# Mixing, norms and gate of the first two token tiles moved from the output stage into attention

## Chip, cores and metric

The kernel runs on one core of one Trainium2 chip. The metric is the device time of one execution in microseconds. Three executions of the kernel before took 4513.93, 4527.63 and 4528.14 us, median 4527.63. A trace was taken of one more, which took 4494.11 us; its span, from the first to the last instruction, is 4492.0 us, and 2.1 us lie around it.

## What is computed

Two blocks follow one another on 1024 tokens of width 1024. The change lies in the first block, which has two layers. In each layer three branches (a gated delta rule, attention, a recurrent "rwkv" branch) are computed from one projection, and then mixed, gated and projected out. What matters here is the end of a layer, and within the branches their last norms:

```
# end of gdn_branch: sum of both directions, RMS norm per head of 64
o = rms_norm(bidir_merge(o), norm_g)                      # 6 heads -> 384 columns
# mla_branch: softmax(q k^T) v per block of 128 queries   # 6 heads -> 384 columns
# end of rwkv7_branch: sum of both directions, norm per head of 64, bonus added
y = ((y - mean) * lax.rsqrt(var + RWKV_LN_EPS)).reshape(b, l, RWKV_W) * ln_g + ln_b   # 4 heads -> 256 columns
return y + bonus.reshape(b, l, RWKV_W)
# end of the layer
mix = jnp.concatenate([y_gdn, y_mla, y_rwkv], axis=-1)    # 1024 columns
mix = mix * jax.nn.silu(cols['gate'])
x = x + mix @ w_out[layer]
```

The norms of the gated delta branch and of the rwkv branch depend on neither each other nor attention; only the columns 384 to 767 of the mix come from attention.

## The kernel before, in words

Everything is in 32-bit floating point. The first block is a loop over two layers, and each layer is a row of stages. A stage is one block of five instruction streams, one for each engine, each in the order written by hand; engines wait for each other on semaphores. At the end of a stage all engines meet at a barrier, so no instruction of a stage starts before the stage ahead has ended on every engine. The last three stages of a layer are the ones that matter.

*mla_up* (lines 2180 to 2408) norms and projects queries, keys and values. Its SyncE also loads, early, what the output stage needs first: the two directions of the gated delta output (`gi0`), the two directions and the bonus of rwkv (`ri0`), the gate (`gate0`), all for the first 256 tokens, and the output weights (`wo`).

*attend* (line 2410 on) goes through 48 tile heads: 8 tiles of 128 query tokens, 6 heads each, number j. For each j, TensorE computes a 128 x 1024 score tile (`scores`, line 2419) into one of two pairs of PSUM banks. VectorE takes the row maximum (`top`, line 2488) and multiplies it by the negative scale; ScalarE takes the exponential with the sum of each row (`expo`, line 2472); TensorE turns the eight 128 x 128 pieces (`turn`, line 2430) into two PSUM banks, of which VectorE copies one (`turned`, line 2497) and ScalarE the other (line 2479). For every two heads, a group g, TensorE multiplies with the values (`weigh`, line 2441), VectorE copies the result (`weighed`, line 2505), TensorE turns it back (`back`, line 2447), and VectorE scales it by the reciprocal of the sums into `om` (`scale`, line 2513). TensorE's order within a group is: turn the even head, weigh the group before, scores two heads on, turn the odd head, turn back, scores two heads on. VectorE's order for head j is: copy of head j, then the copy or the scaling of the group before, then the maximum of head j + 2. A turning waits for both copies of the head before it, since there is one pair of banks for it. SyncE stores each finished token tile to `mla_hbm`.

*out* (line 2567 on) handles four pairs of token tiles, p = 0 to 3. `mixed(p)` on VectorE (line 2650) adds the directions, takes squares, sums and means, applies the scales, the gains and the bonus, and multiplies with the gate; `silu(p)` and `scales(p)` on ScalarE (lines 2612 and 2617) make the gate and the reciprocal roots, as Ln followed by Exp. ScalarE holds the table of one of these functions at a time: Silu, Ln and Exp each stand behind a table load in its stream. TensorE then turns the eight pieces of one token tile (`turn`, line 2722), ScalarE copies them (line 2630), TensorE projects (line 2732: 8 pieces, 2 halves of 512 columns), and VectorE adds the sum to the residual (line 2702). The written orders are:

```
TensorE: turn 0, turn 1, then for t = 0..7: project t, turn t + 2
VectorE: mixed 0, mixed 1, summed 0, mixed 2, summed 1, summed 2, mixed 3, summed 3..7
ScalarE: silu 0, scales 0, copies 0, silu 1, scales 1, copies 1, silu 2, copies 2, scales 2, ...
SyncE:   mla rows of pair 0, branches 1, residual 0, residual 1, branches 2 (waits for mix 0), store 0, store 1, ...
```

`branches(p)` are the loads of pair p: two of `gi`, three of `ri`, the gate, the mla rows. All go through SyncE's one queue.

Of the kernel before, what the change touches and what calls it, by code (L numbers as in the profile page):

```python
# [29 lines left out]
P = 128  # L30
# [104 lines left out]
def build(nc, io, values):  # L135
    with ExitStack() as ctx:
# [198 lines left out]
        with nc.Fori(0, DEPTH) as L:  # L335
# [1833 lines left out]
            gate0 = sbuf(early, "gate_in0", [P, 2, DM])  # L2169

# [3 lines left out]
            with ExitStack() as st:  # L2174
# [3 lines left out]
                with ExitStack() as st2:  # L2178
# [6 lines left out]
                    cn = sbuf(st2, "cn", [P, NT, QR + KVR])  # L2185
                    cT = sbuf(st2, "cT", [P, 2, 3, P])
                    qk = sbuf(st2, "qk", [P, 2, 2 * MH, QK])
                    tr = sbuf(st2, "tr", [P, 2, 2, MH, ROPE])
# [205 lines left out]
                with ExitStack() as st2:  # L2394
# [11 lines left out]

                    begin("attend")
                    with nc.Block() as block:
# [57 lines left out]
                        def _(act):  # L2466
                            def expo(j):
                                s = j % 2
                                act.wait_ge(*VEC[f"nm{j}"])
                                if j >= 2:  # L2470
                                    act.wait_ge(*PE[f"t{j - 2}_1"])
                                act.activation(pr[:, s, :].rearrange("p (b n) -> p b n", b=2), ps[:, SCORES + 2 * s:SCORES + 2 * s + 2, :], FN.Exp,  # L2472
                                               bias=nm[:, j:j + 1], scale=SC, accum_out=den[:, j:j + 1]).then_inc(*ACT(f"p{j}"))
                            expo(0)
                            for j in range(NU):
                                act.wait_ge(*PE[f"t{j}_1"])
# [7 lines left out]
                        def _(vec):  # L2484
# [22 lines left out]
                            def scale(g):  # L2507
# [3 lines left out]
                                if t >= 2 and h == 0:  # L2511
# [3 lines left out]
                                                  ALU.mult).then_inc(*VEC(f"o{g}"))  # L2515
                            top(0)
# [25 lines left out]
            with ExitStack() as st:  # L2542
# [4 lines left out]
                mix = sbuf(st, "mix", [P, 2, 2, DM])  # L2547
                mT = sbuf(st, "mT", [P, 2, KD, P])
                xt = sbuf(st, "x_t", [P, 4, DM])
                s = sbuf(st, "s_sum", [P, 2, GW])  # L2550
                y = sbuf(st, "y_sum", [P, 2, RW])
                sq = sbuf(st, "sq_o", [P, 2, GW])
                g_ss = sbuf(st, "g_ss", [P, 2 * GH])
                r_ss = sbuf(st, "r_ss", [P, 2 * RH])
                mean = sbuf(st, "mean", [P, 2 * RH])
                g_rs = sbuf(st, "g_rs", [P, 2 * GH])
                r_rs = sbuf(st, "r_rs", [P, 2 * RH])
                TURNED, SUM_AT = 0, 2

                def h64(ap):  # L2560

                    return ap.rearrange("p t (h n) -> p (t h) n", n=GD)
# [913 lines left out]
```

## Time and profile before

| what | us |
|---|---|
| profiled execution, its own time | 4494.11 |
| span of the trace | 4492.0 |
| median of the runs shown | 4527.63 |
| TensorE busy | 3923.5 (87%) |
| VectorE busy | 2121.6 (47%) |
| ScalarE busy | 1243.4 (28%) |
| attention, first layer, first scores to last scaling | 1072.66 to 1260.90 |
| output stage, first layer: first VectorE work, first transposes | 1264.17, 1278.47 |
| output stage, second layer: first VectorE work, first transposes | 2659.84, 2674.15 |

The trace is of one execution on the chip. Busy time counts from the start of an instruction to its modelled end. Matmuls in 32-bit floating point run in two passes, and each pass is an instruction of the trace, so a projection of one token tile is 32 of them. A matmul's end is modelled, so busy times of TensorE overlap slightly. The granted clock of TensorE is shown in the window views as a share: 1.00 is 2.4 GHz and 0.50 is 1.2 GHz.

### The profile page before, as it was taken

To read this page: it belongs to the slowest core of one execution; us is meant where nothing else is said; L and a number is where in the kernel's file an instruction comes from. 1 tells how busy PE (TensorE), PEld (TensorE's weight loads), DVE (VectorE), ACT (ScalarE), POOL (GpSimd) and SP (SyncE) were. 2 spreads that over 40 slices of the span, in tenths; PEclk is the share of its full clock that TensorE was granted. 3 is DMA by queue.
4 is the path that set the end of the run, shared out by engine and by line. 5 is a ranking of instruction groups with operands and counts; after the bars stand their busy time and mean duration, and the time that the engine had idled before them with its cause. 6 is when DMAs were issued, how large, how long until landed. Compare 5 with 4: busy or idle time off the path is not lost. (4 is left out here: it accounts for less than half of the span.)

```text
span 4492.0 us, 51000 instructions
## 1 busy us (share of the span) xinstructions
PE 3923.5 (87%) x20536; PEld 2480.8 (55%) x20536; DVE 2121.6 (47%) x3747; ACT 1243.4 (28%) x2063; POOL 276.1 (6%) x236
## 2 busy tenths in 40 slices
PE   6957898888987977798897988499999997999999
PEld 4436646675644546644775654267776675444443
DVE  2376256655561256346664662256666665200001
ACT  2233244424432143144433441311111111200003
POOL 0011000000000011010000000012222220000000
PEclk9978798989998988699889999699999998999999
DMA  4210212112033221111112022301111103111120
GB/s 147 107 58 29 75 30 79 41 34 81 10 137 114 105 66 31 52 46 49 48 54 93 8 89 94 112 29 40 41 38 41 40 24 119 37 41 38 38 84 38
DMA packets 264192, 273.62 MB, mean 61 GB/s; under 512 B 11712, under 2 KB 235072, under 8 KB 263888
## 3 DMA queue, kind: packets, MB, share of 16 engines
q1 hardware_dynamic: 263952, 270.29, 18.1%
q8 instruction: 166, 2.72, 0.3%
q14 instruction: 74, 0.61, 0.0%
HBM read 196.40 MB, written 78.05 MB: 61 GB/s over the span
## 5 line engine op out<-in xcount | busy, mean ns | idle before, releaser
L3270 PE MATMUL ps<-hT,wr 128*128 128x512 f32 x768 | 332.8, 595 | 16.4 <-DMA wr<-in_w_in 16.4
L3059 DVE SCALAR_TENSOR_TENSOR cv<-glu,params,cv 128x1024 f32<-128x1024 f32 x240 | 338.3, 1410 | 6.1
L1408 PE MATMUL ps<-hT,w_cols_g 128*128 128x512 f32 x576 | 254.6, 601 | 20.1 <-DMA w_cols_g<-in_w_in 20.1
L3270 PEld LDWEIGHTS ps<-hT,wr 128*128 128x128 f32 x768 | 146.6, 191 | 202.5 <-issue 184.5
L2732 PE MATMUL ps<-w_out,mT 128*128 128x512 f32 x512 | 223.2, 595 | 0.0
L3390 DVE TENSOR_TENSOR zs<-zs,ps 128x1024 f32<-128x1024 f32 x16 | 19.5, 1220 | 407.7 <-PE ps L3270 407.7
L494 PE MATMUL ps<-hT,w_cols 128*128 128x512 f32 x448 | 203.7, 615 | 0.0
L1408 PEld LDWEIGHTS ps<-hT,w_cols_g 128*128 128x128 f32 x576 | 110.9, 193 | 158.8 <-issue 136.6
L2419 PE MATMUL ps<-kT,qT 96*128 96x512 f32 x384 | 188.4, 614 | 4.1 <-PEq L156 4.1
L2488 DVE TENSOR_REDUCE mx<-ps 128x1 f32<-128x1024 f32 x96 | 117.5, 1224 | 103.7 <-PE ps L2419 103.7
L1642 PE MATMUL ps<-fw,fh 128*128 128x384 f32 x512 | 166.3, 487 | 0.0
L2732 PEld LDWEIGHTS ps<-w_out,mT 128*128 128x128 f32 x512 | 96.7, 191 | 116.5 <-issue 116.5
L494 PEld LDWEIGHTS ps<-hT,w_cols 128*128 128x128 f32 x448 | 88.1, 198 | 113.5 <-issue 113.4
L1642 PEld LDWEIGHTS ps<-fw,fh 128*128 128x128 f32 x512 | 96.7, 190 | 67.5 <-issue 2.0
L2881 PE MATMUL ps<-w_i,hT 128*128 128x128 f32 x1152 | 132.6, 275 | 0.0
L2881 PEld LDWEIGHTS ps<-w_i,hT 128*128 128x128 f32 x1152 | 130.6, 192 | 0.0
L3035 POOL TENSOR_TENSOR Sp<-Sp,Rp 128x520 f32<-128x520 f32 (+1 forms) x56 | 88.4, 1579 | 639.7 <-DVE W L3076 639.7
L886 PE MATMUL ps<-KR_w,rw 64*128 64x256 f32 x512 | 83.3, 458 | 46.4 <-POOL KR_w L1050 24.3
L2430 PEld LDWEIGHTS ps<-consts,pr 128*128 128x128 f32 x768 | 85.9, 141 | 68.7 <-ACT pr L2472 45.5
L992 PE MATMUL ps<-G_w,AT_w 128*128 128x32 f32 x128 | 28.1, 402 | 106.6 <-DVE G_w L1247 106.6
L2865 PE MATMUL ps<-hT,w_f 128*128 128x347 f32 x384 | 115.4, 460 | 6.6 <-DMA w_f<-in_w_in 6.6
L2872 PE MATMUL ps<-hT,w_q 128*128 128x512 f32 x256 | 111.9, 595 | 9.1 <-DVE attn L3084 9.1
(479 smaller groups left out, 7376.4 us busy)
## 6 DMA issues: line engine op xcount, KB each, us to landing
fh<-hT_hbm SPq DMA_DIRECT2D x32, 512.0 KB, 4.5
x<-x_hbm SPq DMA_DIRECT2D x25, 512.0 KB, 6.9
wr<-in_w_in SPq DMA_DIRECT2D x24, 512.0 KB, 3.8
w_cols_g<-in_w_in SPq DMA_DIRECT2D x18, 512.0 KB, 3.9
hT_hbm<-hT SPq DMA_DIRECT2D x2, 4096.0 KB, 12.0
kb_raw_w<-kb_hbm SPq DMA_DIRECT2D x32, 256.0 KB, 3.2
hT<-hT_hbm SPq DMA_DIRECT2D x2, 4096.0 KB, 13.7
gate_in<-gate_hbm SPq DMA_DIRECT2D x8, 1024.0 KB, 8.7
```

Of the source, the lines that this page charges most:

```text
L494: q = pe.matmul(ps[:, proj_bank(n, b), :], lhsT=wc[:, n % 3, k, :], rhs=hT[:, k, P + b * 512:P + (b + 1) * 512], start=(k == 0), stop=(k = ...
L1408: q = pe.matmul(ps[:, proj_bank(n, b), :], lhsT=wc[:, n % 3, k, :], rhs=hT[:, k, P + b * 512:P + (b + 1) * 512], start=(k == 0), stop=(k = ...
L1642: q = pe.matmul(ps[:, WB + n % 2, 0:FILL], lhsT=fh[:, n % 2, k, :], rhs=fw[:, k, :], start=(k == 0), stop=(k == KD - 1))
L2419: q = pe.matmul(ps[:, SCORES + 2 * (j % 2) + b, :], lhsT=qT[:, h, t * P:(t + 1) * P], rhs=kT[:, h, b * 512:(b + 1) * 512], start=True, sto ...
L2488: vec.tensor_reduce(mx[:, j:j + 1], ps[:, SCORES + 2 * s:SCORES + 2 * s + 2, :].rearrange("p b n -> p (b n)"), AX, ALU.max).then_inc(*VEC( ...
L2732: q = pe.matmul(ps[:, sum_bank(t, b), :], lhsT=mT[:, t % 2, k, :], rhs=wo[:, k, 512 * b:512 * (b + 1)], start=(k == 0), stop=(k == KD - 1))
L2865: q = pe.matmul(ps[:, BANK_X + b, 0:LONG], lhsT=wt[n][:, k, :], rhs=hT[:, k, T0 + b * LONG:T0 + (b + 1) * LONG], start=(k == 0), stop=(k = ...
L2872: q = pe.matmul(ps[:, bank + b, :], lhsT=wt[n][:, k, :], rhs=hT[:, k, P + b * 512:P + (b + 1) * 512], start=(k == 0), stop=(k == KD - 1))
L2881: q = pe.matmul(ps[:, BANK_X + b, (t % 3) * P:(t % 3 + 1) * P], lhsT=hT[:, k, t * P:(t + 1) * P], rhs=wt["i"][:, k, :], start=(k == 0), st ...
L3035: pool.tensor_tensor(S4[:, :, 0, :], S4[:, :, 0, :], R4[:, :, 1, (1 << k) - 1:1 << k].broadcast_to([P, n, 1 << k]), ALU.mult).then_inc(*PO ...
L3059: vec.scalar_tensor_tensor(out=cv[:, h % 2, :], in0=src, scalar=w, in1=cv[:, h % 2, :], op0=ALU.mult, op1=ALU.add).then_inc(*VEC(f"tap{h}_ ...
L3270: q = pe.matmul(ps[:, two_banks(j) + b, :], lhsT=wr[:, j % NW, k, :], rhs=x_in[:, k, b * HALF:(b + 1) * HALF], start=(k == 0), stop=(k == ...
```

## The change

Pair 0 of the output stage is worked on during attention. VectorE does one operation of it ahead of the copy of each of the heads 18 to 26 (`moments`, nine steps; step 5 is two operations) and 34 to 41 (`mixed`, eight steps). ScalarE does the SiLU of the gate ahead of its copy of head 22, and the Ln and Exp of the scales ahead of its copy of head 30. SyncE waits for the stores of token tiles 0 and 1 and loads their mla rows back within attention, ahead of the store of tile 2. In the output stage pair 0 disappears from VectorE and ScalarE; TensorE's transposes of tiles 0 and 1 wait for nothing; ScalarE copies tiles 0 and 1 first; the loads of pair 2 wait for no mix, as their buffers are free. So that the memory suffices, sums and squares are written over the loaded inputs (`s`, `y` and `sq` are views of `gi` and `ri`), the buffer `mix` lives from mla_up on, and three buffers of mla_up (`cn`, `cT`, `tr`) become views of it.

The diff, cut to its core:

```diff
+                    MOMENTS_AT, SILU_AT, SCALES_AT, MIXED_AT = 18, 22, 30, 34
@@ attend, ScalarE
+                            def silu():
+                                act.activation(gate0[:, :, :], gate0[:, :, :], FN.Silu).then_inc(*ACT("gate"))
+                            def scales():
+                                act.wait_ge(*VEC["gss"])
+                                act.activation(g_rs[:, :], g_ss[:, :], FN.Ln, bias=cst("eps"), scale=1.0 / GD).then_inc(*ACT("ln_g"))
...
                             for j in range(NU):
+                                if j == SILU_AT:
+                                    silu()
+                                if j == SCALES_AT:
+                                    scales()
                                 act.wait_ge(*PE[f"t{j}_1"])
@@ attend, VectorE
+                            def moments(n):
+                                s, sq, y = gi0[:, 0], gi0[:, 1], ri0[:, 0]
+                                if n == 0:
+                                    vec.tensor_tensor(s, s, gi0[:, 1], ALU.add).then_inc(*VEC("s"))
+                                elif n == 1:
+                                    vec.tensor_tensor(y, y, ri0[:, 1], ALU.add).then_inc(*VEC("y"))
...
+                            def mixed(n):
...
+                                elif n in (6, 7):
+                                    vec.wait_ge(*VEC["r4"])
+                                    vec.wait_ge(*VEC["g2_1"])
+                                    vec.wait_ge(*DMA["mla_in"])
+                                    vec.wait_ge(*ACT["gate"])
+                                    vec.tensor_tensor(m[:, n - 6, :], m[:, n - 6, :], gate0[:, n - 6, :], ALU.mult).then_inc(*VEC(f"mix{n - 6}"))
                             for j in range(NU):
+                                if MOMENTS_AT <= j < MOMENTS_AT + 9:
+                                    moments(j - MOMENTS_AT)
+                                if MIXED_AT <= j < MIXED_AT + 8:
+                                    mixed(j - MIXED_AT)
@@ attend, SyncE
+                                if t == 1:
+                                    sp.wait_ge(*DMA["o_out0"])
+                                    sp.wait_ge(*DMA["o_out1"])
+                                    sp.dma_start(mix[:, 0, :, GW:2 * GW], rows(mla_hbm[0:2 * P, :])).then_inc(*DMA("mla_in"))
@@ out, SyncE
-                            if p >= 2:
+                            if p >= 3:
                                 sp.wait_ge(*VEC[f"mix{p - 2}"])
-                        sp.dma_start(mix[:, 0, :, GW:2 * GW], rows(mla_hbm[0:2 * P, :])).then_inc(*DMA("mla_in0"))
@@ out, ScalarE
-                        silu(0)
-                        scales(0)
                         turned(0)
+                        turned(1)
                         silu(1)
                         scales(1)
-                        turned(1)
                         silu(2)
@@ out, VectorE
-                        mixed(0)
                         mixed(1)
@@ out, TensorE
-                            pe.wait_ge(*VEC[f"mix{t // 2}"])
+                            if t >= 2:
+                                pe.wait_ge(*VEC[f"mix{t // 2}"])
```

What stands where in the streams: first ScalarE in attention, at head 22; `pr` are the probabilities, `pT` the turned ones, `gate_in` the gate. Before:

```order
L2472 ACTIVATE pr,den<-ps,nm 128x1024
L2479 COPY pT<-ps 128x512
L2472 ACTIVATE pr,den<-ps,nm 128x1024
L2479 COPY pT<-ps 128x512
L2472 ACTIVATE pr,den<-ps,nm 128x1024
```

Now, from the exponential of head 22 to the copy of head 23:

```order
L2484 ACTIVATE pr,den<-ps,nm 128x1024
L2487 ACT_TABLE_LOAD
L2487 ACTIVATE gate_in<-gate_in 128x2048
L2508 COPY pT<-ps 128x512
L2484 ACT_TABLE_LOAD
L2484 ACTIVATE pr,den<-ps,nm 128x1024
L2508 COPY pT<-ps 128x512
```

Between the exponential and the copy of one head stand a table load and the SiLU, and ahead of the next exponential a second load. At head 30 the scales stand likewise, with two loads, two Ln and two Exp.

VectorE in attention, the heads 40 and 41 with the maxima ahead of them; `mx` and `nm` are the maximum and its scaled negative, `om` the output. Before:

```order
L2488 TENSOR_REDUCE mx<-ps 128x1
L2491 TENSOR_SCALAR nm<-mx 128x1
L2497 COPY pT<-ps 128x512
L2499 RECIPROCAL inv<-den 128x1
L2505 COPY oT<-ps 128x128
L2488 TENSOR_REDUCE mx<-ps 128x1
L2491 TENSOR_SCALAR nm<-mx 128x1
L2497 COPY pT<-ps 128x512
L2499 RECIPROCAL inv<-den 128x1
L2513 TENSOR_TENSOR om<-ps,inv 128x128
```

Now:

```order
L2517 TENSOR_REDUCE mx<-ps 128x1
L2520 TENSOR_SCALAR nm<-mx 128x1
L2599 TENSOR_TENSOR mix<-mix,gate_in 128x1024
L2526 COPY pT<-ps 128x512
L2528 RECIPROCAL inv<-den 128x1
L2534 COPY oT<-ps 128x128
L2517 TENSOR_REDUCE mx<-ps 128x1
L2520 TENSOR_SCALAR nm<-mx 128x1
L2599 TENSOR_TENSOR mix<-mix,gate_in 128x1024
L2526 COPY pT<-ps 128x512
L2528 RECIPROCAL inv<-den 128x1
L2542 TENSOR_TENSOR om<-ps,inv 128x128
```

The added operation stands between the maximum of the head after and the copy of the head itself: the maximum of an odd head stands ahead of the copy of an even one, and the other way round.

ScalarE at the start of the output stage; `mT` is the turned mix, `g_rs` and `r_rs` are the scales. Before:

```order
L2615 ACT_TABLE_LOAD
L2615 ACTIVATE gate_in<-gate_in 128x2048
L2619 ACT_TABLE_LOAD
L2619 ACTIVATE g_rs<-g_ss,consts 128x12
L2621 ACTIVATE r_rs<-r_ss,consts 128x8
L2623 ACT_TABLE_LOAD
L2623 ACTIVATE g_rs<-g_rs 128x12
L2625 ACTIVATE r_rs<-r_rs 128x8
L2630 COPY mT<-ps 128x512 x2
```

Now:

```order
L2708 COPY mT<-ps 128x512 x4
L2693 ACT_TABLE_LOAD
L2693 ACTIVATE gate_in<-gate_in 128x2048
L2697 ACT_TABLE_LOAD
L2697 ACTIVATE g_rs<-g_ss,consts 128x12
L2699 ACTIVATE r_rs<-r_ss,consts 128x8
L2701 ACT_TABLE_LOAD
L2701 ACTIVATE g_rs<-g_rs 128x12
```

The first SiLU of the stage is now that of pair 1, behind the four copies of tiles 0 and 1, and the scales of pair 1 follow it.

## Rows read from the trace of the kernel before

**Rows 1.** Window view, first layer's output stage until the first transposes (columns named)

```profile
core 0: us, PE busy (x) PEld busy (x) DVE busy (x) ACT busy (x) POOL busy (x), PEclk, DMA share, GB/s
1261.00:1278.40 17.40, 0.00 (x0) 0.00 (x0) 12.69 (x18) 6.67 (x8) 0.00 (x0) 0.59 0.79 287
```

**Rows 2.** Timeline, same stage: start, duration, engine, line, operation, idle before and releaser

```profile
1264.17 0.96 DVE L2656 TENSOR_TENSOR s_sum<-gi 128x768 f32<-128x768 f32 x1 [3.26 <-PEq L156]
...
1267.10 0.47 SPq L2579 DMA_DIRECT2D gate_in<-gate_hbm  x1
...
1269.61 0.69 DVE L2674 TENSOR_REDUCE r_ss<-sq_o 128x8 f32<-128x512 f32 x1
...
1272.19 0.96 DVE L2677 TENSOR_TENSOR s_sum<-s_sum,g_rs 128x768 f32<-128x768 f32 x1 [1.29 <-ACT g_rs L2623]
...
1276.13 2.29 DVE L2695 TENSOR_TENSOR mix<-mix,gate_in 128x2048 f32<-128x2048 f32 x1
...
1278.47 3.83 PE L2722 MATMUL ps<-consts,mix 128*128 128x128 f32 x16 [17.90 <-DVE mix L2695]
...
1282.38 1.91 ACT L2615 ACTIVATE gate_in<-gate_in 128x2048 f32<-128x2048 f32 x1
...
1284.31 1.28 ACT L2619 ACT_TABLE_LOAD   x1
...
1287.65 0.96 DVE L2677 TENSOR_TENSOR s_sum<-s_sum,g_rs 128x768 f32<-128x768 f32 x1 [2.60 <-ACT g_rs L2623]
...
1297.01 1.04 PE L2722 MATMUL ps<-consts,mix 128*128 128x128 f32 x8
```

**Rows 3.** Timeline, output stage of the second layer

```profile
2659.84 0.96 DVE L2656 TENSOR_TENSOR s_sum<-gi 128x768 f32<-128x768 f32 x1 [3.26 <-PEq L156]
...
2674.15 3.47 PE L2722 MATMUL ps<-consts,mix 128*128 128x128 f32 x16 [17.90 <-DVE mix L2695]
...
2691.19 1.04 PE L2722 MATMUL ps<-consts,mix 128*128 128x128 f32 x8
```

**Rows 4.** DMA issues between 1267.05 and 1267.6: count, KB each, us to landing

```profile
gate_in<-gate_hbm SPq DMA_DIRECT2D x1, 1024.0 KB, 8.7
ri<-rwkv_hbm SPq DMA_DIRECT2D x1, 256.0 KB, 5.9
```

**Rows 5.** Timeline of attention, first layer, one pair of heads

```profile
1150.87 1.23 DVE L2488 TENSOR_REDUCE mx<-ps 128x1 f32<-128x1024 f32 x1 [1.61 <-PE ps L2419]
...
1151.65 1.88 PE L2419 MATMUL ps<-kT,qT 96*128 96x512 f32 x4
...
1152.20 0.69 DVE L2497 COPY pT<-ps 128x512 f32<-128x512 f32 x1
...
1153.33 0.19 ACT L2472 ACTIVATION_READ_ACCUMULATOR pr<-ps,nm 128x1 f32 x1
1153.57 1.23 DVE L2488 TENSOR_REDUCE mx<-ps 128x1 f32<-128x1024 f32 x1 [0.41 <-PE ps L2419]
...
1153.57 1.09 PE L2430 MATMUL ps<-consts,pr 128*128 128x128 f32 x8
...
1154.70 0.59 ACT L2479 COPY pT<-ps 128x512 f32<-128x512 f32 x1 [1.18 <-PE ps L2430]
...
1155.18 1.12 ACT L2472 ACTIVATE pr<-ps,nm 128x1024 f32<-128x1024 f32 x1
...
1156.19 0.20 ACT L2472 ACTIVATION_READ_ACCUMULATOR pr<-ps,nm 128x1 f32 x1
...
1158.31 1.04 PE L2430 MATMUL ps<-consts,pr 128*128 128x128 f32 x8
```

**Rows 6.** Windows of 1 us, both layers, then one TensorE timeline row

```profile
1264.00:1265.00 1.00, 0.00 (x0) 0.00 (x0) 0.83 (x1) 0.87 (x1) 0.00 (x0) 0.50 0.00 0
1284.00:1285.00 1.00, 1.00 (x4) 0.33 (x3) 1.00 (x2) 0.98 (x2) 0.00 (x0) 0.76 0.99 328
2677.00:2678.00 1.00, 1.00 (x7) 0.76 (x6) 0.97 (x3) 1.00 (x1) 0.00 (x0) 0.94 1.05 386
...
4370.88 9.68 PE L3310 MATMUL ps<-hT,merged 128*128 128x512 f32 x22 [2.66 <-DVE merged L3396]
```

More of the change, by code:

```diff
@@ L2169, in build, with h64 @@
             gate0 = sbuf(early, "gate_in0", [P, 2, DM])
+            mix = sbuf(early, "mix", [P, 2, 2, DM])
+            g_ss = sbuf(early, "g_ss", [P, 2 * GH])
+            r_ss = sbuf(early, "r_ss", [P, 2 * RH])
+            mean = sbuf(early, "mean", [P, 2 * RH])
+            g_rs = sbuf(early, "g_rs", [P, 2 * GH])
+            r_rs = sbuf(early, "r_rs", [P, 2 * RH])
+            mflat = mix[:, :, :, :].rearrange("p a b n -> p (a b n)")
+            def h64(ap):
+                return ap.rearrange("p t (h n) -> p (t h) n", n=GD)
             def rows(ap):
@@ L2473, in expo @@
                                                bias=nm[:, j:j + 1], scale=SC, accum_out=den[:, j:j + 1]).then_inc(*ACT(f"p{j}"))
+                            def silu():
[3 more added lines that the diff above has]
+                                act.activation(g_rs[:, :], g_ss[:, :], FN.Ln, bias=cst("eps"), scale=1.0 / GD).then_inc(*ACT("ln_g"))
+                                act.wait_ge(*VEC["rss"])
+                                act.activation(r_rs[:, :], r_ss[:, :], FN.Ln, bias=cst("rw_eps"), scale=1.0 / RD).then_inc(*ACT("ln_r"))
+                                act.wait_ge(*ACT["ln_g"])
+                                act.activation(g_rs[:, :], g_rs[:, :], FN.Exp, scale=-0.5).then_inc(*ACT("g_rs"))
+                                act.wait_ge(*ACT["ln_r"])
+                                act.activation(r_rs[:, :], r_rs[:, :], FN.Exp, scale=-0.5).then_inc(*ACT("r_rs"))
                             expo(0)
                             for j in range(NU):
+                                if j == SILU_AT:
+                                    silu()
+                                if j == SCALES_AT:
+                                    scales()
                                 act.wait_ge(*PE[f"t{j}_1"])
@@ new lines, in mixed @@
+                            def mixed(n):
+                                s, y, m = gi0[:, 0], ri0[:, 0], mix[:, 0]
+                                if n == 0:
+                                    vec.wait_ge(*ACT["g_rs"])
+                                    vec.tensor_tensor(h64(s), h64(s), col(g_rs[:, :], GD), ALU.mult).then_inc(*VEC("g1"))
+                                elif n == 1:
+                                    vec.wait_ge(*ACT["r_rs"])
+                                    vec.tensor_tensor(h64(y), h64(y), col(r_rs[:, :], RD), ALU.mult).then_inc(*VEC("r1"))
+                                elif n in (2, 3):
+                                    vec.wait_ge(*VEC["g1"])
+                                    vec.tensor_tensor(m[:, n - 2, 0:GW].rearrange("p (h n) -> p h n", n=GD), s[:, n - 2, :].rearrange("p (h n) -> p h n", n=GD),
+                                                      rep(par("gdn_g"), GH), ALU.mult).then_inc(*VEC(f"g2_{n - 2}"))
+                                elif n == 4:
+                                    vec.wait_ge(*VEC["r1"])
+                                    vec.tensor_tensor(y, y, rep(par("ln_g"), 2), ALU.mult).then_inc(*VEC("r2"))
+                                elif n == 5:
+                                    vec.wait_ge(*VEC["r3"])
+                                    vec.wait_ge(*VEC["r2"])
+                                    vec.tensor_tensor(m[:, :, 2 * GW:], y, ri0[:, 2], ALU.add).then_inc(*VEC("r4"))
+                                elif n in (6, 7):
[4 more added lines that the diff above has]
+                                    vec.tensor_tensor(m[:, n - 6, :], m[:, n - 6, :], gate0[:, n - 6, :], ALU.mult).then_inc(*VEC(f"mix{n - 6}"))
```

74 lines of the change are left out of this document (42 added, 32 removed).

## The prediction

> **What bounds the kernel now.** I read the page's slices first: TensorE is busy nearly throughout, so only its holes can be won. Then the timeline of one hole, at the start of the output stage of the first layer. There the reader is to see that TensorE does nothing from 1261.0 to 1278.4 [rows 1], while VectorE and ScalarE prepare the first two token tiles: sums and moments from 1264.17, the scales ready for VectorE at 1272.19, the product with the gate ending at 1276.13 + 2.29 = 1278.42; only then the first transposes at 1278.47 [rows 2]. The out projections follow without a hole. The second layer has the same picture: block begins at 2659.84, tile 2's transposes at 2691.19 [rows 3]. Last I read two heads of attention [rows 5], since that is where the work goes: TensorE runs score matmuls until 1151.65 + 1.88 = 1153.53 and turns the next probabilities at 1153.57; the exponential that this turning waits for ended at 1153.33 + 0.19 = 1153.52. So attention is bound by TensorE and, with no slack, by the chain of maximum (DVE), exponential (ACT) and turning (PE) of every even head. The odd head has slack: its exponential ends at 1156.39, its turning starts at 1158.31.
>
> **Out stage, what goes.** Transposes of tiles 0 and 1 no longer wait. They can start when the block opens, 1264.2 instead of 1278.47, 14.3 us earlier. What is late next: after tile 0's projection TensorE must transpose tile 2, which needs the second pair's mixing, and that is now first in line and waits for its own loads. Before, those loads had 14 us of cover. Now:
> - The gate of pair 1 was issued at 1267.10 [rows 2] and took 8.7 us [rows 4], landing at 1275.8. The load of mla rows that stood ahead of it is gone: 128 x 768 numbers of four bytes, 0.39 MB, 1.2 us at the 328 GB/s that a microsecond full of transfers shows [rows 6]. From issue order alone it would gain only the issue's slot, some 0.4 us. Landing is between 1274.6 and 1275.4; I take 1274.6, as the transfers queue one behind the other.
> - ScalarE's order is copies, SiLU, then scales, so the scales wait for the gate though they don't need it: 1274.6 + 1.91 (SiLU [rows 2]) = 1276.5. From the table load for Ln at 1284.31 to the first scaling on VectorE at 1287.65 are 3.34 us [rows 2]: 1279.9. VectorE's moments are no limit: the whole part from 1264.17 to 1269.61 + 0.69 = 1270.30 is 6.1 us, and started with the last rwkv rows (issued just ahead of the gate, 5.9 us to landing [rows 4], less the same 1.2: about 1271.5) ends near 1277.6, before the second Ln.
> - From the first scaling to the end of the gate product: 1272.19 to 1278.42 = 6.23 us. Pair 1 is mixed at 1286.1, tile 2's transposes start at 1286.2.
> - TensorE's own work would be done earlier: from its first transposes to those of tile 2 it took 1297.01 - 1278.47 = 18.5 us in layer 1 and 2691.19 - 2674.15 = 17.0 in layer 2 [rows 2, 3]. From an opening at 1264.2 and 2659.9 that gives 1282.7 and 2676.9, so it waits some 3.5 us in layer 1 and, by the next lines, 4.9 in layer 2.
>
> Against 1297.01 before, layer 1 gains 10.8 us. Layer 2, with the same 22.0 us from block start: 2659.84 + 22.0 = 2681.8 against 2691.19, 9.3 us. Together 20.1. Behind this point all is shifted alike: pair 2 needs 14 us of VectorE and TensorE asks for it two projections (29 us) later; its loads no longer wait for mix 0, only stand behind the residual rows in the queue. SiLU of pair 2 stands ahead of the copies of tile 2 on ScalarE, but these are wanted only after tile 1's projection, 14 us on. The loads of pair 3 stand behind the store of tile 1, which shifts with TensorE.
>
> **Clock.** TensorE's granted clock is at 0.50 in the microsecond from 1264, after it had been idle since 1261 [rows 1, 6]. In layer 1, restarted at 1278.47, it came back within the microsecond from 1284; in layer 2, restarted at 2674.15, the microsecond from 2677 already has 0.94 [rows 3, 6]. So a restart runs 3 to 6 us at 1.2 instead of 2.4 GHz, which loses 1.5 to 3 us of dense matmul. The slow start at the block's opening costs nothing now, as the wait for pair 1 absorbs it; but that wait, 3 to 5 us, can itself drop the clock for tile 1's projection. A gap of 2.66 us ahead of 4370.88 did not drop it: the 22 passes behind it took 9.68 us [rows 6], 0.44 each, which is the full rate. I take 1.75 us per layer, 3.5 in all, bounds 0 and 6.
>
> **Attention, what is added.** In each layer 17 head tiles get VectorE work and two get ScalarE work; the order listing of the front shows where.
> - SiLU at head 22 (even): behind an exponential ending at 1153.52 come a table load of 1.28, SiLU 1.91, the copy of 0.59, a table load back of 1.28, the odd exponential with its accumulator (1155.18 to 1156.39 = 1.21): 1159.8, against a turning at 1158.31 [rows 2, 5]. TensorE waits 1.55 us.
> - Scales at head 30 (even): load, two Ln, load, two Exp took 3.4 us in the out stage (the 3.34 above and the end of the last Exp). 1153.52 + 3.4 + 0.59 + 1.21 = 1158.7: 0.45 us.
> - VectorE: an operation at an even head sits in the 1.6 us that VectorE idles before the maximum at 1150.87 and costs nothing. At an odd head it stands between the maximum of the even head and the copy at 1152.20, which ends 1152.89 and frees the bank for the turning at 1153.57: 0.68 us of room. Sizes are those of the out stage: about 0.69 for the 512-wide ones (hidden to within 0.05). Two are longer: the mean and the centring, two operations in one step at head 23, behind the SiLU's wait and so covered by it; and the second half of the gate product at head 41, half of 2.29 = 1.15, which pushes the turning by 0.45.
>
> Per layer 1.55 + 0.45 + 0.45 = 2.5 us, two layers 5.0. From below, nothing, if TensorE's queue covers it. From above, all of it in full: ScalarE 1.28 + 1.91 + 1.28 + 3.4 = 7.9, VectorE 13 (14.25 from 1264.17 to 1278.42 less the 1.29 of waiting that 1272.19 shows). I take 2.5, the value of the rows in which the work sits.
>
> The mla reload inside attention waits on SyncE for tiles 0 and 1's stores; behind it stand only later stores, wanted a whole token tile (188 us of attention by eight, 23 us) later. The waits added to VectorE and ScalarE look back at least four heads, 15 us: the scales made at head 30 are used from head 34 on, the gate of head 22 and the mla rows of the first twelve heads at head 40, and the Ln at head 30 reads sums of heads 22 and 25. Were one of them late, the copy of the turned probabilities behind it, and so TensorE's next turning, would wait; none is. The shared buffers of the up-projection move no instruction. All this costs nothing.
>
> **Sum.** -20.1 + 3.5 + 5.0 = -11.6 us on the profiled execution's 4494.1: 4482.5, 0.26% less. On the median of the runs shown, 4527.6, which is 0.7% above that execution, the same share gives 4516.
>
> **The rivals.**
> *Full gain.* The loads arrive sooner and pair 1 is mixed when tile 0's projection ends: 14.3 us in each layer, no clock loss, 28.6 - 5.0 = 23.6, median 4504. For it: no load waits for mix 0 any more. Against: pair 1's gate landed at 1275.8 before, and 11 us of ScalarE and VectorE work follow it.
> *The wait only changes its name.* The gate lands no earlier than before (+1.2 us per layer), both waits cost 3 us of clock, and the SiLU's gap in attention costs a clock drop of its own, 1.5 per layer: -20.1 + 2.4 + 6 + 5 + 3 = -3.7, median 4524, no change that can be told.
> *Slower.* If each VectorE operation delays the next maximum by its whole length, because the chain of maximum, exponential and turning has no slack, attention pays 13 + 2.0 us per layer: -20.1 + 3.5 + 30 = +13, median 4541. It decides once the operations cost more than 6 us per layer beyond ScalarE's 2.0. For it: the tie of 1153.52 and 1153.57. Against: the 1.61 and 0.41 us that VectorE idles before the two maxima.
> *Dearer table switches.* If a switch in the busy exponential stream costs twice the 1.28 us of the row, four per layer add 5.1 us: -11.6 + 10.2 = -1.4, median 4526. Against: in the out stage the load for Ln stands at 1284.31, 0.02 us behind the end of the SiLU at 1282.38 + 1.91 [rows 2]. The Trainium skill, "ScalarE: Activation LUTs", section "What ACT_TABLE_LOAD costs", speaks for this rival: it counts a drain of about 1.38 us beside the load's 1.28, 2.66 us for every switch, and by it the sum would be about -0.6 us. The duration of the load agrees with the trace, 1.28 us; the drain I don't find in these rows, so the sum goes by 1.28.
>
> **How the numbers follow.** Forecast as summed (-6 to -17) 0.55, full gain 0.10, the wait changes its name 0.20, dearer switches 0.05, slower 0.10. A measurement of this kernel can tell about 0.3%, 13.6 us, from no change. The forecast lies just inside: somewhat under half of its chance falls beyond -13.6, with the full gain 0.36; the rest of it and the two middle rivals are within, 0.56; slower by over 0.3% is part of its rival, 0.08. The likeliest case alone spans 4510 to 4522; the range, with the full gain at one end and the nearer part of the slower rival at the other, and the runs' own spread of 14 us, is 4500 to 4535.
>
> **What would show it.** In the profile after: TensorE's first transposes right at the opening of the out block; one wait of TensorE for mix of 3 to 5 us about 18 us later, ended by VectorE; the first scaling on VectorE some 15.8 us after the block opens; in attention one hole of about 1.5 us and one of 0.5 in TensorE, ended by the exponential. No wait at tile 2 would mean full gain; a longer time per head over heads 18 to 41 would prove the VectorE part wrong; a low clock over tile 1's projection would price the clock term.

## The result

| | us, median | runs | lowest to highest |
|---|---|---|---|
| kernel before | 4506.41 | 22 | 4488.34 to 4556.01 |
| changed kernel | 4490.97 | 22 | 4468.66 to 4525.33 |

The ratio is 0.9962, with a 95% interval from 0.9943 to 0.998: the change makes the kernel 0.38% faster, between 0.20 and 0.57%. Forecast was 0.26% faster, and that lies in the interval. The time itself, 4516 with a range from 4500 to 4535, was missed: 4490.97 lies below the range. Of the 25 us between 4516 and 4490.97, 21 are not the change's: the kernel before, given as 4527.6 from three runs, has a median of 4506.4 over 22, of which those three are a part.

### The profile page after: what moved, and what is told of

Its sections match the earlier page's. It is cut to its first block and busy times, and to the rows that moved or that the text cites. A ratio compares the mean times of both kernels' runs of the same rounds, so it can differ in the third digit from the quotient of the medians.

```text
span 4515.2 us, 51008 instructions
## 1 busy us (share of the span) xinstructions
PE 3970.3 (88%) x20536; PEld 2519.0 (56%) x20536; DVE 2120.4 (47%) x3749; ACT 1245.7 (28%) x2065; POOL 276.0 (6%) x236
```

## The profile after

The execution profiled after the change is one of the long ones (span 4515.2 us against 4492.0), so the two pages can't be compared as wholes. The stages that the change touches can. I measure attention from its first scores to the first load of the output stage, and the output stage from there to the end of the last projection:

| stage | before | after | difference |
|---|---|---|---|
| attention, layer 1 | 191.47 | 193.19 | +1.72 |
| output stage, layer 1 | 134.43 | 124.64 | -9.79 |
| attention, layer 2 | 191.28 | 192.75 | +1.47 |
| output stage, layer 2 | 132.94 | 125.78 | -7.16 |
| sum | 650.1 | 636.4 | -13.8 |

Timeline of the first layer's output stage, changed kernel (start, duration, engine, line, operation, idle before and what ended it):

```profile
1275.17 0.88 SPq L2656 DMA_DIRECT2D gi<-gdn_hbm  x2
1275.21 3.73 PE L2797 MATMUL ps<-consts,mix 128*128 128x128 f32 x16 [3.65 <-PEq L156]
...
1278.73 14.92 PE L2807 MATMUL ps<-w_out,mT 128*128 128x512 f32 x32
...
1282.30 0.69 DVE L2734 TENSOR_TENSOR ri<-ri 128x512 f32<-128x512 f32 x1 [1.94 <-DMA ri<-rwkv_hbm]
...
1284.94 1.91 ACT L2693 ACTIVATE gate_in<-gate_in 128x2048 f32<-128x2048 f32 x1 [4.08 <-DMA gate_in<-gate_hbm]
...
1290.22 0.96 DVE L2752 TENSOR_TENSOR gi<-gi,g_rs 128x768 f32<-128x768 f32 x1 [2.05 <-ACT g_rs L2701]
...
1294.16 2.29 DVE L2770 TENSOR_TENSOR mix<-mix,gate_in 128x2048 f32<-128x2048 f32 x1
...
1296.51 1.09 PE L2797 MATMUL ps<-consts,mix 128*128 128x128 f32 x8 [2.85 <-DVE mix L2770]
```

The first transposes stand 0.04 us behind the opening, where before they came 14.3 us later [rows 2]. Then TensorE waits 2.85 us for pair 1, whose gate landed 9.8 us after the opening and whose mixing ended 21.3 us after it. In the second layer the same wait is longer, and the projection behind it is slow:

```profile
2708.46 1.97 PE L2797 MATMUL ps<-consts,mix 128*128 128x128 f32 x8 [3.94 <-DVE mix L2770]
2710.22 15.97 PE L2807 MATMUL ps<-w_out,mT 128*128 128x512 f32 x32
```

The projection took 15.97 us instead of the 13.90 of an undisturbed one (15.60 in the first layer). The windows (PE busy, PEld, DVE, ACT, POOL, granted clock, DMA share, GB/s) say why, first layer and then second:

```profile
1295.00:1296.00 1.00, 0.00 (x0) 0.00 (x0) 1.00 (x1) 0.00 (x0) 0.00 (x0) 1.00 1.03 410
1298.00:1299.00 1.00, 1.00 (x3) 0.48 (x2) 1.00 (x2) 0.91 (x1) 0.00 (x0) 0.50 0.73 285
...
2707.00:2708.00 1.00, 0.00 (x0) 0.00 (x0) 1.00 (x1) 0.00 (x0) 0.00 (x0) 0.78 1.05 418
2713.00:2714.00 1.00, 1.00 (x2) 0.46 (x2) 0.97 (x3) 1.00 (x1) 0.00 (x0) 0.50 0.00 0
```

TensorE idled, the clock went from 2.4 to 1.2 GHz shortly after the restart (layer 1) or before it (layer 2), and tile 1's projection began at half rate.

In attention, ScalarE and TensorE at head 22 and behind, first layer:

```profile
1169.86 1.28 ACT L2487 ACT_TABLE_LOAD   x1
...
1171.16 1.91 ACT L2487 ACTIVATE gate_in<-gate_in 128x2048 f32<-128x2048 f32 x1
1172.97 0.57 ACT L2508 COPY pT<-ps 128x512 f32<-128x512 f32 x1
1173.56 1.28 ACT L2484 ACT_TABLE_LOAD   x1
...
1174.85 1.11 ACT L2484 ACTIVATE pr<-ps,nm 128x1024 f32<-128x1024 f32 x1
...
1176.11 1.09 PE L2442 MATMUL ps<-consts,pr 128*128 128x128 f32 x8 [1.31 <-ACT pr L2484]
```

The chain is load, SiLU, copy, load, exponential, turning, and TensorE's hole is 1.31 us. The scales at head 30 leave a hole of 0.25 us (score matmuls end at 1206.69 by their usual pace of 1.83 us, the turning starts at 1206.94). The third hole is VectorE's, at the gate product of head 41:

```profile
1247.93 0.68 DVE L2526 COPY pT<-ps 128x512 f32<-128x512 f32 x1
...
1248.72 1.06 PE L2442 MATMUL ps<-consts,pr 128*128 128x128 f32 x8 [0.70 <-ACT pr L2484]
```

The row names the exponential, but that ended at 1248.00; what ended last was VectorE's copy, at 1248.61.

The difference of the whole stage, 1.72 and 1.47 us, mixes the cost of the added work with the stage's start, where TensorE's wait for the first exponential differs from trace to trace (0.95 and 0.77 us before, 0.32 and none here). What lies behind the start repeats closely. These are the first score matmuls of heads 2 and 47, kernel before and then the changed one:

```profile
1079.91 1.88 PE L2419 MATMUL ps<-kT,qT 96*128 96x512 f32 x4
1251.08 1.88 PE L2419 MATMUL ps<-kT,qT 96*128 96x512 f32 x4
...
1088.60 1.88 PE L2431 MATMUL ps<-kT,qT 96*128 96x512 f32 x4
1262.06 1.88 PE L2431 MATMUL ps<-kT,qT 96*128 96x512 f32 x4
```

From one to the other are 171.17 us before, in both layers, and 173.46 and 173.54 with the change. So the added work costs attention 2.3 and 2.4 us, and the remaining difference of the stage comes mostly from its start.

## Where the missing 21 us are

The part of a layer from the first matmul of the rwkv recurrence (line 886) to the first projection of the gated delta branch (line 1408) is the same code in both kernels, and in the first layer it lies ahead of everything that was changed. Instructions of the two lines in the first layer, kernel before (duration min, median, max in ns, first and last start):

```profile
L886 PE MATMUL ps<-KR_w,rw x256: 376/376/792, 260.4 to 411.9; 64*128 64x256 f32 x128
...
L1408 PE MATMUL ps<-hT,w_cols_g x288: 592/592/1222, 525.1 to 662.0; 128*128 128x512 f32 x144
```

and changed kernel:

```profile
L886 PE MATMUL ps<-KR_w,rw x256: 376/376/792, 260.3 to 413.6; 64*128 64x256 f32 x128
...
L1408 PE MATMUL ps<-hT,w_cols_g x288: 592/592/1222, 536.2 to 672.6; 128*128 128x512 f32 x144
```

They are 264.7 us against 275.9. The windows over the whole part show what differs: before in the first layer, after in the first layer, after in the second.

```profile
260.40:525.10 264.70, 182.09 (x1745) 157.67 (x1745) 146.98 (x330) 90.32 (x220) 30.55 (x40) 0.76 0.16 51
...
260.30:536.20 275.90, 194.06 (x1745) 168.10 (x1745) 147.14 (x330) 90.43 (x220) 30.41 (x40) 0.73 0.16 49
1645.50:1930.00 284.50, 202.25 (x1744) 175.87 (x1744) 147.10 (x330) 90.35 (x220) 30.41 (x41) 0.70 0.15 48
```

The work is the same, some 1745 matmuls; the mean granted clock is 0.76, 0.73 and 0.70. In eleven traces (before, after, and the nine experiments below) this part takes in the first layer 264.6 or 264.7 us three times and 275.7 to 276.3 eight times; in the second layer 264.5 to 264.9 three times, 275.9 to 276.3 six times and 284.5 or 284.6 twice. The part behind it, up to attention's first scores, takes between 542 and 570 us without such steps, and there too the mean granted clock goes with the length: 0.91 for the shortest and 0.86 for the longest. Whole runs show the same. Of the 22 runs of the changed kernel the shortest (4468.66 us) had a mean granted clock of 0.923, the longest two (4517.02 and 4525.33) 0.911; of 23 later runs of the kernel before the shortest (4503.88) had 0.918, the longest (4551.75) 0.905. So single runs of one kernel scatter with the granted clock, and the three runs given for the kernel before happened to be long ones: all lie above the median of the 22, one above all but two. Three runs are no anchor for such a kernel. Why one run is granted more of the clock than another stays open.

## Experiments

For each, the stages of both layers as above; `sum` is attention and output stage of both layers, `heads 2 to 47` the stretch of attention between the first score matmuls of these two heads. Each row is one trace, the kernel before has only the one, and the whole times of single runs say nothing here, as they scatter by more than any of these effects.

| kernel | attention 1, 2 | heads 2 to 47 | output stage 1, 2 | sum |
|---|---|---|---|---|
| before | 191.47, 191.28 | 171.17, 171.17 | 134.43, 132.94 | 650.1 |
| change | 193.19, 192.75 | 173.46, 173.54 | 124.64, 125.78 | 636.4 |
| change again | 193.09, 192.71 | 173.45, 173.51 | 125.70, 126.45 | 638.0 |
| no ScalarE work | 192.04, 191.35 | 171.89, 171.90 | 125.55, 124.93 | 633.9 |
| SiLU first | 191.98, 192.25 | 172.20, 172.20 | 126.11, 125.75 | 636.1 |
| scales first | 194.32, 194.20 | 173.54, 173.53 | 125.84, 123.82 | 638.2 |
| odd heads | 193.96, 194.02 | 173.94, 173.94 | 124.78, 124.86 | 637.6 |
| early pair 1 | 193.25, 193.81 | 173.51, 173.44 | 118.63, 119.49 | 625.2 |
| even heads | 191.60, 191.24 | 171.43, 171.43 | 125.91, 124.90 | 633.7 |
| best | 192.55, 192.86 | 171.44, 171.44 | 119.48, 119.62 | 624.5 |
| best again | 191.68, 191.86 | 171.37, 171.38 | 118.82, 118.73 | 621.1 |

The sum of the same kernel differs by 1.6 us (change) and 3.4 us (best) from trace to trace; heads 2 to 47 repeat to 0.1 us, so what is changed within attention is read there.

**No ScalarE work in attention.**

```diff
-                                if j == SILU_AT:
-                                    silu()
-                                if j == SCALES_AT:
-                                    scales()
...
-                                    vec.tensor_tensor(h64(s), h64(s), col(g_rs[:, :], GD), ALU.mult).then_inc(*VEC("g1"))
+                                    vec.tensor_tensor(h64(s), h64(s), col(g_ss[:, :], GD), ALU.mult).then_inc(*VEC("g1"))
```

> The changed kernel without the SiLU, Ln and Exp of pair 0 in attention (VectorE multiplies with the raw sums; the mix of the first two tiles is not the reference's). Theory: two table switches and their functions cost TensorE 1.3 us at head 22 and 0.25 at head 30, so attention, from the first scores to the first load of the output stage, is 1.6 us shorter in each layer than the changed kernel's 193.2 and 192.75, and what is left over the kernel before (191.5 and 191.3) is the VectorE part. Rival: the holes are VectorE's and stay, 193.

Attention is 1.15 and 1.40 us shorter than in the change; from head 2 to 47 it is 1.6 us shorter in both layers, as expected, and 0.7 us longer than before. Waits of TensorE in its first layer's attention (timeline rows with an idle time):

```profile
1182.62 1.07 PE L2442 MATMUL ps<-consts,pr 128*128 128x128 f32 x8 [0.25 <-ACT pr L2484]
1252.01 1.06 PE L2442 MATMUL ps<-consts,pr 128*128 128x128 f32 x8 [0.63 <-ACT pr L2484]
```

The hole of 1.31 us is gone; VectorE's hole of head 41 stays (0.63), and a new one of 0.25 us shows where mean and centring stand, which the SiLU had covered, as the prediction said. ScalarE's share is confirmed: it is 1.6 of the 2.3 us that attention pays.

**SiLU ahead of the first exponential.**

```diff
+                            silu()
                             expo(0)
                             for j in range(NU):
-                                if j == SILU_AT:
-                                    silu()
```

> The SiLU of pair 0 is done before the first exponential of attention, where ScalarE sits idle for about 7 us, instead of at head 22. Theory: load 1.28, SiLU 1.91 and load back 1.28 fit into that idle time, the hole of 1.3 us at head 22 goes, attention is 1.3 us shorter in each layer (about 191.9 and 191.4). Rival: the hole moves to head 0, because the first maximum is waited for by then, and attention keeps its 193.

Attention takes 191.98 and 192.25 us, 1.2 and 0.5 us less. The hole at head 22 is gone in the timeline; the uncovered centring takes 0.26 back. From head 2 to 47 the gain is 1.3 us in both layers. That the stage shows less in layer 2 is its start: TensorE waits 0.64 us for the first exponential there, and not at all in the change. This wait isn't the SiLU's: the load back had ended at 2500.02, and ScalarE went on to wait for VectorE's maximum until 2500.30. So the theory holds.

**Scales ahead of the SiLU in the output stage.**

```diff
-                        silu(1)
                         scales(1)
+                        silu(1)
                         silu(2)
```

> In the output stage ScalarE makes the scales of pair 1 before its SiLU. Theory: the sums are ready 12.4 us after the stage opens, the first scaling on VectorE comes at 14.3 instead of 15.05, TensorE's wait for pair 1 shrinks from 2.9 to about 2.2 us (layer 1), the stage by 0.7 us: not the gate's landing but the rwkv rows' is then the bound. Rival (the prediction's step that the scales wait for the gate and by it alone): the first scaling comes 3.2 us after the sums that VectorE could have had without the gate, and some 2 us are won.

The first scaling came 14.96 and 14.44 us after the opening (15.05 and 14.99 in the change), tile 2's transposes at 21.24 and 20.72 (21.34 and 21.27): 0.1 and 0.55 us instead of 0.7. The rival with 2 us falls. The gate was not the only late load: in the second layer VectorE waited for the rwkv rows, and their sums of squares were only just ready:

```profile
2680.90 0.69 DVE L2734 TENSOR_TENSOR ri<-ri 128x512 f32<-128x512 f32 x1 [2.08 <-DMA ri<-rwkv_hbm]
...
2686.20 0.30 ACT L2699 ACTIVATE r_rs<-r_ss,consts 128x8 f32<-128x8 f32 x1 [1.95 <-DVE r_ss L2749]
```

In layer 1 these rows came later still:

```profile
1292.04 0.69 DVE L2734 TENSOR_TENSOR ri<-ri 128x512 f32<-128x512 f32 x1 [2.29 <-DMA ri<-rwkv_hbm]
```

That is 7.80 us after the opening, where the change had them at 7.13, and in layer 2 it is 7.28 against 7.12. Without these 0.67 and 0.16 us the first scaling would come at 14.3 in both layers, which is the figure of the theory: the rows' landing is the bound. Why the rows landed later isn't shown. Attention is 1.13 and 1.45 us longer here than in the change though nothing was edited there: its first eight score matmuls took 6.96 and 6.83 us instead of 5.37, and from head 2 to 47 it is the same.

**VectorE's long operations on odd heads.**

```diff
-                    MOMENTS_AT, SILU_AT, SCALES_AT, MIXED_AT = 18, 22, 30, 34
+                    MOMENTS_AT, SILU_AT, SCALES_AT, MIXED_AT = 19, 22, 30, 35
```

> Both rows of VectorE work in attention start one head later (19 and 35), so the long operations (0.95 us) fall on odd heads, where there are about 0.7 us of room, and the short ones on even heads. Theory: three or four long ones push TensorE by 0.25 us each, attention is 0.5 to 1.0 us longer in each layer than the changed kernel's. Rival (VectorE only has to keep up on average): the same within 0.2 us. Rival (every operation delays the next maximum by its length): no change either between the parities, but then the changed kernel would have been 13 us longer, which it is not.

Attention is 0.8 and 1.3 us longer than in the change, of which from head 2 to 47 come 0.5 and 0.4; the rest is the stage's start. Three new holes of the same size stand at the heads with 0.95 us of work; two of them and the SiLU's:

```profile
1174.90 1.06 PE L2442 MATMUL ps<-consts,pr 128*128 128x128 f32 x8 [0.32 <-ACT pr L2484]
1182.79 1.06 PE L2442 MATMUL ps<-consts,pr 128*128 128x128 f32 x8 [0.32 <-ACT pr L2484]
1188.73 1.09 PE L2442 MATMUL ps<-consts,pr 128*128 128x128 f32 x8 [1.06 <-ACT pr L2484]
```

Of each 0.32 us, 0.04 stand there without the work too, as [rows 5] show (1153.53 to 1153.57); by the starts of the score matmuls each of the three delays what follows by 0.25 us, as expected. So the room at an odd head is about 0.70 us of the 0.95, where [rows 5] gave 0.68. The hole of the SiLU is 0.25 us shorter than in the change (1.06 against 1.31), which is why three times 0.25 come to only 0.5. It is the place of the work that costs, not its amount.

**Pair 1 loaded in attention.** The buffer `hT`, free at that time, takes its rows and gate.

```diff
+            hf = hT[:, :, :].rearrange("p k n -> p (k n)")
+            gi1 = hf[:, 0:4 * GW].rearrange("p (e t n) -> p e t n", e=2, t=2)
...
+                            c1 = slice(2 * P, 4 * P)
+                            for e in range(2):
+                                sp.dma_start(gi1[:, e, :, :], rows(gdn_hbm[e, c1, :])).then_inc(*DMA("pair1"))
...
+                            sp.dma_start(gate1[:, :, :], rows(gate_hbm[c1, :])).then_inc(*DMA("pair1"))
...
-                        branches(1)
                         residual(0)
```

> The changed kernel, and the rows, the gate and the mla rows of pair 1 are loaded during attention as well (into a buffer that is free by then), so that VectorE's and ScalarE's work on pair 1 starts when the output stage opens. Theory: what kept the changed kernel from the whole 14.3 us per layer is the landing of pair 1's loads and the clock that falls in the wait for them; then TensorE's wait ahead of tile 2 goes, tile 2's transposes start 17 to 18.5 us after the opening instead of 21.3, and the output stage takes 119 to 121 us instead of 124.6 and 125.8. Rival: ScalarE and VectorE are the bound, not the loads: pair 1's mixing ends no earlier than 20 us after the opening, and the stage stays above 123 us.

The output stage takes 118.63 and 119.49 us, a little better than expected. First layer:

```profile
1273.54 0.92 SPq L2682 DMA_DIRECT2D x_t<-x_hbm  x2
1273.58 3.46 PE L2815 MATMUL ps<-consts,mix 128*128 128x128 f32 x16 [4.20 <-PEq L156]
...
1276.88 13.90 PE L2825 MATMUL ps<-w_out,mT 128*128 128x512 f32 x32
...
1284.25 0.96 DVE L2769 TENSOR_TENSOR hT<-hT,g_rs 128x768 f32<-128x768 f32 x1 [3.93 <-ACT g_rs L2716]
...
1288.18 2.29 DVE L2788 TENSOR_TENSOR mix<-mix,hT 128x2048 f32<-128x2048 f32 x1
...
1290.61 1.04 PE L2815 MATMUL ps<-consts,mix 128*128 128x128 f32 x8
```

The first scaling comes 10.7 us after the opening, pair 1 is mixed at 16.9, and tile 2's transposes follow tile 0's projection at 17.1 without a wait; the clock doesn't fall behind it. So the loads of pair 1, and the clock lost in the wait for them, are what kept the change from the whole 14.3 us. The block's opening costs 0.5 us more here (4.20 against 3.65 of waiting), with one semaphore more to clear and one wait more on SyncE; which of them it is isn't shown.

**Even heads alone.**

```diff
+                    MOMENTS_AT, SCALES_AT, MIXED_AT = 6, 26, 30
...
+                                if j % 2 == 0 and MOMENTS_AT <= j < MOMENTS_AT + 18:
+                                    moments((j - MOMENTS_AT) // 2)
+                                if j % 2 == 0 and MIXED_AT <= j < MIXED_AT + 16:
+                                    mixed((j - MIXED_AT) // 2)
```

> SiLU ahead of the first exponential, and all VectorE operations of pair 0 on even heads alone (6 to 22 and 30 to 44), scales at head 26. Theory: an even head has 1.6 us of VectorE's room, so every operation is free, TensorE's holes of 1.3 and 0.7 us go, and attention takes about 191.7 us in each layer, 0.3 over the kernel before, all of it the scales. Rival: the holes at the odd heads come from the work's amount and not from its place, and attention stays at 192.5 or more.

Attention takes 191.60 and 191.24 us against 191.47 and 191.28 before the change. The stage's start is shorter here than in the trace of before, though; from head 2 to 47 there remain 0.26 us per layer, all of it at the scales, as expected. So VectorE's whole work on pair 0, and the SiLU, are free in attention when they stand at the right places. What TensorE is shown to wait for ScalarE's exponential in the first layer, in total, times and the longest, is the wait at the stage's start:

```profile
PE ps L2442 <- ACT pr L2484: 0.7, 1, 0.7
```

**Best: pair 1 loaded in attention, even heads, and the SiLU first**, timed twice, the second time beside the change. Against the experiment with pair 1 loaded in attention:

```diff
-                    MOMENTS_AT, SILU_AT, SCALES_AT, MIXED_AT = 18, 22, 30, 34
+                    MOMENTS_AT, SCALES_AT, MIXED_AT = 6, 26, 30
...
+                            silu()
                             expo(0)
                             for j in range(NU):
-                                if j == SILU_AT:
-                                    silu()
...
+                                if j % 2 == 0 and MOMENTS_AT <= j < MOMENTS_AT + 18:
+                                    moments((j - MOMENTS_AT) // 2)
```

> Both: pair 1 loaded in attention, SiLU first, even heads only. Theory: the gains add, 14.3 us less 0.3 in each layer, 28 us or 0.6% against the kernel before (ratio about 0.994), against 0.3 to 0.4% of the change alone. Rival (only the traced holes count, elsewhere the time is given back): no better than the change alone, 0.996.

First timing: 4492.98 us (12 runs) against 4508.12 before, ratio 0.9963, interval 0.9937 to 0.9988. The number is the rival's 0.996; the interval reaches down to the 0.994 of the theory and doesn't decide between them. By the stages the gain is 25.6 us of the expected 28; attention is longer than with even heads alone at its start, where the first eight score matmuls took 6.76 and 7.06 us instead of 5.37, and at its end by the 0.5 us of the block's opening; from head 2 to 47 it is the same.

The second timing runs the change and the best kernel side by side, both without an edit.

> The changed kernel once more, beside the best one and the kernel before. By the stages that the change touches it is 13.8 us shorter than the kernel before (attention and output stage of both layers, 636.4 against 650.1), ratio 0.997; the times of single runs scatter by tens of us, as the rwkv stage ahead of attention, which the change does not touch, takes 264.6, 276 or 284.5 us in the traces so far. Theory: in this trace too the rwkv stage has one of these lengths, and attention with the output stage is within 2 us of 636. Rival: the change itself shifts the other stages, and their mean is longer than in the kernel before.

The change again: 4504.26 against 4518.14, ratio 0.9965, interval 0.9941 to 0.9989; its stages sum to 638.0. The rwkv part took 275.8 and 264.7 us, lengths seen before. That the change lengthens other stages is not seen: those of the first layer lie ahead of it and have the same lengths with and without it, and mla_up, whose buffers it moves, takes 63.1 to 64.3 us in all eleven traces (64.0 and 63.8 before). A shift of a few us in the second layer's is not excluded.

> The best kernel once more. By the stages it is 25.6 us shorter than the kernel before and 11.8 shorter than the change, ratios 0.9943 and 0.9974. Theory: the first timing, 0.9963 with an interval from 0.9937 to 0.9988, missed a part of that by scatter, and this one lies at 0.993 to 0.996. Rival: 10 us are given back in stages that were not looked at, and the ratio is 0.996 or above again.

Best again: 4495.33 against 4518.14, ratio 0.9946, interval 0.9919 to 0.9973; its stages sum to 621.1, 29 us under the kernel before, which would be 0.9936. This is on the theory's side, but the interval still holds the rival's 0.996. Both intervals of the best kernel hold what its stages give; by the stages it beats the change by 12 to 17 us, by whole times the two can't be told apart (0.9946 against 0.9965, the intervals overlap).

## Why the prediction was right and wrong, point by point

**The anchor (wrong; this missed the range).** The step that failed is "On the median of the runs shown, 4527.6, which is 0.7% above that execution, the same share gives 4516", with "the runs' own spread of 14 us" in the range. The median of 22 runs is 4506.4, 21 us lower, and single runs lie from 18 us below it to 50 us above. The same share on that median would have given 4495, 4 us from what was measured. It could be seen ahead: the profiled execution was 34 us under the median of the three, more than twice the spread that was allowed. And the range made little use even of the 14 us: its lower end, 4500, lies only 4 us under the 4504 of the full gain.

**The sum (right in size, partly by luck).** -11.6 us were forecast; it is -13.8 by the stages of the profiled executions, -15.4 by the medians, -17 by the ratio. The forecast's terms against the stages: tile 2 reached earlier -20.1, measured -21.7; clock +3.5, measured +4.7; attention +5.0, measured +4.7 behind its start. The start itself was 1.6 us shorter in the trace of the change than in that of before, which no edit caused: without this luck the stages give about -12. The prediction gave a chance of 0.36 to a gain of more than 13.6 us, which is what the medians and the ratio show.

**Output stage opens with the transposes; the wait for pair 1 takes the place of the wait for pair 0 (right).** The gate landed 9.8 us after the opening (10.4 forecast), the first scaling came at 15.05 (15.8), tile 2 at 21.3 (22.0). Each is about 0.7 us earlier, as the gate lands earlier. It was issued 2.8 us after the opening instead of 3.0 and landed 7.0 us after its issue instead of 8.7 [rows 4]:

```profile
gate_in<-gate_hbm SPq DMA_DIRECT2D x1, 1024.0 KB, 7.0
```

That is 1.9 us, where 1.2 had been taken for the load that stood ahead of it; what made up the rest isn't shown. That the gate alone is the limit was right for the change as it stands, but the rwkv rows are less than 1 us behind it, as the experiment with the scales first shows.

**Clock (right, but too small in layer 2).** 1.75 us per layer were taken, with 1.5 to 3 for a drop. The output stage gained 9.79 and 7.16 us, while tile 2 was reached 11.5 and 10.1 us earlier: 1.8 and 3.0 us were given back behind it, where the clock was at 1.2 GHz. The ground for 1.75, that a gap of 2.66 us had not dropped the clock, was weak: in the changed kernel's trace the same gap did (last section).

**Attention (right).** The SiLU was forecast at 1.55, and its hole is 1.31; the scales at 0.45, hole 0.25; the gate product of head 41 at 0.45, hole 0.70; all else at 0. By the starts of the score matmuls the layer pays 2.3 us in sum, against 2.45. The rows of the prediction add up to 1159.79 - 1158.31 = 1.48 for the SiLU and to 0.41 for the scales, so two of its terms are a little too large; the third is too small because half of the gate product takes 1.23 us and not half of 2.29.

**The rivals.** *Full gain* fell: the wait of 2.85 us and more is there; it is had by loading pair 1 in attention. *The wait only changes its name* fell by its sizes: the gate landed 1.9 us earlier, the wait for pair 1 cost 1.8 and 3.0 us of clock and the slow start at the opening was absorbed by it, and attention's holes did not drop the clock (granted 1.00 from 1087 to 1273 us). *Slower* fell, and the experiment with odd heads shows by how far: a quarter of a long operation's length at an odd head. *Dearer table switches* fell: at head 22 the SiLU starts 0.02 us after its load's 1.28 us, and the load back starts at 1173.56, 0.02 us behind the copy that ended at 1173.54. The Trainium skill, "ScalarE: Activation LUTs", section "What ACT_TABLE_LOAD costs", counts 2.66 us for a switch with its drain; by an estimate from that figure two such would have made the hole at head 22 about 4 us, and it was 1.31. The load's own 1.28 us agrees.

## What to carry to other kernels

Work moved under a stage that is bound by a tight chain costs by its place: find, between two links of the chain, where the engine that takes the work is idle, and put it there in pieces that fit. On even heads here 13 us of VectorE cost nothing; on odd heads each piece of 0.95 us cost 0.25. When a wait goes, ask at once which loads had been hidden behind it: they were the next bound here, and loading them a stage earlier took another 12 us off the two output stages. And before a time is named for a kernel whose runs scatter, compare its stages, not its totals: the effect was visible to 2 or 3 us in two traces whose totals differed by 23 us the other way, and inside attention, behind the stage's start, to 0.1 us.

## What the runs showed of the hardware

An unchanged stretch of code, the rwkv part with TensorE busy for some 70% of it, ran at a mean granted clock of 0.76, 0.73 or 0.70 in different executions and took 264.6, 276 or 284.5 us, with nothing between in eleven traces. The part behind it spread over 542 to 570 us without steps, and the traces differ by it more than by the steps. In both the shorter executions are, on the whole, those with the higher granted clock.

The length of a wait alone does not tell whether the clock falls. In the changed kernel a wait of 2.85 us was followed by a fall to 1.2 GHz. No fall followed the wait of 2.66 us ahead of 4370.88 in the kernel before [rows 6]. Behind the same wait in the changed kernel's trace the clock was at 1.2 GHz, and 19 passes took 11.46 us, 0.60 each instead of 0.44:

```profile
4390.97 11.46 PE L3385 MATMUL ps<-hT,merged 128*128 128x512 f32 x19 [2.67 <-DVE merged L3471]
...
4391.00:4392.00 1.00, 1.00 (x2) 0.48 (x3) 0.00 (x0) 0.00 (x0) 0.00 (x0) 0.50 0.00 0
```

A wait of 3.18 us, ahead of 3761.22 in the experiment without ScalarE work, left the clock at 1.00.
